# First loads in another order, MLP weight copies in the middle stage, and no barrier between the middle stage and the MLP

**Trace summary.** The page is one execution under the profiler, slowest core; times in us unless marked ns, Lnnn a source line. Parts: engine busy times, 40 slices in busy tenths (PEclk is TensorE's granted clock), DMA queues, the critical chain, the costliest instruction groups (busy, mean ns, idle before and its releaser), DMA issues.

```text
span 3607.8 us, 76553 instructions; the slowest of 8 cores (3584.6 to 3607.8 us)
## 1 busy us (share of the span) xinstructions
PE 3222.2 (89%) x27840; PEld 1836.3 (51%) x27900; DVE 1279.6 (35%) x1964; ACT 1914.0 (53%) x2341; POOL 843.6 (23%) x768
## 2 busy tenths in 40 slices
PE   1799998827889999999999999964999999999998
PEld 1444444413434445454445455433667667676675
DVE  1554444403624453554535535440212112122121
ACT  0355555514579999899998998701222222122221
POOL 2534443301201110211211101131222222222222
PEclk9999999968989999999999999986999999999999
DMA  9425438992151121210211202027111111011110
GB/s 172 117 65 91 95 81 121 141 64 57 68 176 54 36 73 42 67 60 31 73 43 60 71 19 85 25 83 239 42 48 59 36 53 59 31 59 40 50 59 24
DMA packets 114626, 258.66 MB, mean 72 GB/s; under 512 B 18784, under 2 KB 59872, under 8 KB 108384
## 3 DMA queue, kind: packets, MB, share of 16 engines
q1 hardware_dynamic: 93760, 207.61, 20.3%
q0 software_dynamic: 20512, 46.14, 11.5%
HBM read 221.19 MB, written 103.83 MB: 90 GB/s over the span
## 4 chain that ended last, share of the span: by engine, by line
PE 78%; ACT 5%; DMA 5%; issue 4%; SPq 3%; DVE 2%; POOL 1%; ACTq 0%; DVEq 0%; POOLq 0%
PE PS L1549 32%; PE PS L1905 30%; PE PS L934 14%; ACT P L1657 3%; DMA xt<-xs 2%; ACT PT L1109 1%; SPq L1455 1%; SPq L1461 1%; DMA xt<-xp 1%; DMA GF<-gf 1%; PE PS L1056 1%; DMA skn<-ident 1%; PE PS L1621 1%; DVE hT L1161 0%; SPq L2031 0%
## 5 line engine op out<-in xcount | busy, mean ns | idle before, releaser
L1657 ACT ACTIVATE P<-PS 128x1024 bf16<-128x1024 f32 x1152 | 1131.6, 1029 | 118.1 <-PE PS L1549 88.4
L1549 PE MATMUL PS<-P,VA 64*128 64x512 bf16 x4608 | 678.0, 377 | 2.9 <-ACT P L1657 0.8
L1905 PE MATMUL PS<-h,W 128*128 128x256 bf16 x5120 | 567.8, 274 | 55.7 <-ACT rl L1955 34.8
L1905 PEld LDWEIGHTS PS<-h,W 128*128 128x128 bf16 x5120 | 503.0, 98 | 121.3 <-issue 56.1
L1905 PE MATMUL PS<-W,UT 128*128 128x512 bf16 x2500 | 549.4, 379 | 3.2
L1955 ACT ACTIVATE rl<-PS 128x512 f32<-128x512 f32 x320 | 190.8, 597 | 587.9 <-PE PS L1905 537.4
L1549 PE MATMUL PS<-QT,KTA 64*128 64x512 bf16 x2304 | 451.3, 378 | 18.9 <-DMA QT<-QTD 9.8
L1109 ACT ACTIVATE PT<-PS 128x1024 bf16<-128x1024 f32 (+3 forms) x400 | 330.7, 841 | 247.3 <-PE PS L934 243.7
L1905 PEld LDWEIGHTS PS<-W,UT 128*128 128x128 bf16 x2560 | 250.2, 98 | 298.0
L1549 PEld LDWEIGHTS PS<-P,VA 64*128 64x128 bf16 x4608 | 256.8, 94 | 213.1 <-issue 29.3
L1549 PE MATMUL PS<-h,wG 64*128 64x512 bf16 x2560 | 360.9, 376 | 4.4 <-DVE mm L1678 2.4
(11 more groups left out here) (136 smaller groups left out, 3532.2 us busy)
## 6 DMA issues: line engine op xcount, KB each, us to landing
X<-x SPq DMA_DIRECT2D x40, 512.0 KB, 3.6
x<-X SPq DMA_DIRECT2D x20, 1024.0 KB, 7.4
xt<-xs SPq DMA_DIRECT2D x32, 512.0 KB, 5.7
xr<-xs SPq DMA_DIRECT2D x32, 512.0 KB, 5.0
ys<-x SPq DMA_DIRECT2D x32, 512.0 KB, 3.0
HT<-hT SPq DMA_DIRECT2D x10, 1024.0 KB, 8.5
h<-HT SPq DMA_DIRECT2D x10, 1024.0 KB, 7.0
HT<-hm SPq DMA_DIRECT2D x10, 1024.0 KB, 3.9
```

What stands on the lines that cost most here:

```text
L1549: return e.matmul(out, lhsT=l, rhs=r, start=first, stop=last, skip_group_check=True)
L1657: e.activation(out=P2[u % N_P2][:, :, :].rearrange("p h q -> p (h q)"), in_=pair2(b), func=AF.Exp, scale=0.125).then_inc(exp2, 1)
L1905: return e.matmul(out, lhsT=l, rhs=r, start=first, stop=last, skip_group_check=True)
```

**Old kernel.**

| what | value |
| --- | --- |
| time, median of 3 runs (lowest, highest) | 3905.96 us (3605.98, 4136.73) |
| the profiled execution's own time | 3609.35 us |
| its span (slowest of 8 cores) | 3607.8 us |
| PE busy | 3222.2 us (89%) |
| ACT busy | 1914.0 us (53%) |
| DVE busy | 1279.6 us (35%) |
| POOL busy | 843.6 us (23%) |
| chain that ended last: PE, ACT, DMA, issue, sync queue | 78%, 5%, 5%, 4%, 3% |

**Computes.**

```python
def layer(x, c, ...):
    sh1, sc1, g1, sh2, sc2, g2 = modulation(c, w_mod, b_mod)
    h = rmsnorm(x, n1) * (1 + sc1) + sh1
    aq, ak, av, bq, bk, bv, ga, gb = split(h @ w_in)          # 1024 -> 4352
    a_o = attention(rope(norm(aq)), [ctx_ak, rope(norm(ak))], [ctx_av, av])   # bidirectional
    b_o = neighbourhood_attention(bq, bk, bv, ctx_bk, ctx_bv, nat_bias)
    m = (sigmoid(ga) * (a_o @ w_br_a) + sigmoid(gb) * (b_o @ w_br_b)) @ w_out
    x = x + g1 * m
    h2 = rmsnorm(x, n2) * (1 + sc2) + sh2
    x = x + g2 * (square(relu(h2 @ w1)) @ w2)                 # 1024 -> 4096 -> 1024
    return rmsnorm(x, final_norm_g)
```

**Modification.**

1. First loads: four x tiles are fetched at once instead of two (two of them into buffers used later, `LR` and `st2`), the first tile's groups run in another order, the bias table comes in four parts with a semaphore each, and context, `w_a` and `w_mod2` loads are issued later.
2. The eight MLP weight copies are issued by GpSimd in the middle stage, one per tile; the others start at step 6 instead of 12.
3. The end-of-stage waits ahead of the MLP are gone. W1 and W2 are split in quarters, the buffers of stages 2 and 3 are laid out so that those which share an address are freed early, and each MLP load or operation waits for the stage 2 work that frees its memory.

```diff
+        if i == 0:
+            seq = [("BK", 0, 0), ("BK", 0, 1), ("BQ", 0, 0), ("BQ", 0, 1), ("CX", 0, 0), ("CX", 0, 1), ("VQ", 0, 0),
+                   ("KV", 0, 0), ("VQ", 0, 1), ("VQ", 0, 2), ("T", 1, 0), ("KV", 0, 1), ("VQ", 0, 3), ("T", 1, 1), ("QT", 0, 0)]
...
@@ first stage, GpSimd
-            w1v = w1.rearrange("(c p) n -> p c n", p=128)
-            w2v = w2.rearrange("(c p) n -> p c n", p=128)
-            for q in range(4):
-                copies.append((W1d[q, :, :, :], w1v[:, :, q * 1024:(q + 1) * 1024]))
-            for q in range(4):
-                copies.append((W2d[q, :, :, :], w2v[:, q * 8:(q + 1) * 8, :]))
...
-                    e.dma_start(out=BTb[:, :], in_=btab[:, :]).then_inc(bias_ld, 16)
+                    for j in range(4):
+                        cols = slice(2304 * j, 2304 * (j + 1))
+                        e.dma_start(out=BTb[:, cols], in_=btab[:, cols]).then_inc(bias_ld[j], 16)
+                    e.dma_start(out=wm[:, :, :, :].rearrange("p a c n -> p (a c n)"), in_=w_mod2[0, :, :]).then_inc(wm_ld, 16)
...
-                    if n >= 12 and n_copy < len(copies):
+                    if n >= 6 and n_copy < len(copies):
...
@@ first stage, sync
-            for k in range(2):
-                e.dma_start(out=xt[k][:, :], in_=xrows(k * 128, 128)).then_inc(x_ld[k], 16)
+            for k in range(4):
+                e.dma_start(out=x_in(k)[:, :], in_=xrows(k * 128, 128)).then_inc(x_ld[k], 16)
...
@@ middle stage, GpSimd
+            copies = [(W1d[q, :, :, :], w1v[:, :, q * 1024:(q + 1) * 1024]) for q in range(4)]
+            copies += [(W2d[q, :, :, :], w2v[:, q * 8:(q + 1) * 8, :]) for q in range(4)]
...
+                    if s == 0 and n < 8:
+                        o, src = copies[n]
+                        e.dma_start(out=o, in_=src).then_inc(w_copy2, 16)
...
@@ MLP
-        def start3(e):
-            e.wait_ge(end_pe, 2)
-            e.wait_ge(end_act, 2)
-            e.wait_ge(end_dve, 2)
-            e.wait_ge(end_pool, 2)
-            e.wait_ge(end_sp, 2)
...
+        def mlp_in_0(e):
+
+            e.wait_ge(value2, N_UNIT)
+            e.wait_ge(w_copy2, 16 * 8)
+            e.dma_start(out=W1[0][:, :, :], in_=W1d[0, :, :, :]).then_inc(w1_ld[0], 16)
+            e.wait_ge(hm_st, 16 * 3)
+            load_h3(e, 0)
+
+        def mlp_in_1(e):
+
+            e.wait_ge(fill2, g2idx[("B", 7, 7)] + 1)
+            for q in range(1, 4):
+                e.dma_start(out=W1[q][:, :, :], in_=W1d[q, :, :, :]).then_inc(w1_ld[q], 16)
+            e.dma_start(out=W2[1][:, :, :], in_=W2d[1, :, :, :]).then_inc(w2_ld[1], 16)
+            e.wait_ge(evict_b, 80)
+            e.dma_start(out=W2[2][:, :, :], in_=W2d[2, :, :, :]).then_inc(w2_ld[2], 16)
+            e.wait_ge(mt_ready, 80)
+            e.dma_start(out=W2[3][:, :, :], in_=W2d[3, :, :, :]).then_inc(w2_ld[3], 16)
...
@@ MLP, VectorE
-            start3(e)
-            e.wait_ge(g3_ld, 48)
+            e.wait_ge(value2, N_UNIT)
...
+                    if n == 0:
+                        e.wait_ge(g3_ld, 48)
+                        e.wait_ge(x1_half, 80)
```

More of the change, by code:

```diff
@@ L215, in after @@
             n = j[0][1]
[L216 to L220, removed]
+            k = n + 4 if n < 2 else n + 2
+            if n not in (2, 3) and k < 40:
+                self.sp(end, "XL", k)
+                self.done[("XL", k)] = end + 6.0
+                self.job("act", ("N", k), 1.25, [("XL", k), ("T", k // 4 - 1, 1)], 1, ("N", k))
         elif kind == "EV":
@@ L323, in score_ready @@
             deps.append(self.ev("BK", u.key // 4, u.j // 2))
-            deps.append(("BIAS",))
+            deps.append(("BIAS", u.j))
         elif u.kind == "pb":
@@ L352, in make @@
         for x in range(8):
[L353 to L356, removed]
+            self.done[("WM", x)] = 14.0 + 6.0 * (x // 2)
+        self.done[("WM", 8)] = 90.0
+        self.done[("CTX",)] = 50.0
+        for kind, t in (("BK", 38.0), ("BQ", 44.0), ("VQ", 60.0), ("KV", 60.0)):
             self.done[(kind,)] = t
-        for n in range(2):
-            self.done[("XL", n)] = 8.0 + 3.0 * n
+        for n in range(4):
+            self.done[("XL", n)] = 8.0 + 5.0 * n
             self.job("act", ("N", n), 1.25, [("XL", n)], 1, ("N", n))
@@ L498, in piece_of_group @@
             self.job("dve", ("MOD1",), 0.4, [("EV", g)], 0, ("MOD1",))
-            self.done[("BIAS",)] = now + 40.0
+            for j in range(4):
+                self.done[("BIAS", j)] = now + 32.0 + 4.0 * j
             self.job("pool", ("BL",), 1.0, [("M", 0, 7)], 0, ("BL",))
@@ L637, in make @@
                             self.sp(self.now, "QL", hd + 4)
+                        if hd == 63:
+                            self.sp(self.now, "MW", 0)
                         acc = None
@@ L689, in piece_of_merge @@
                 self.done[("HL", n + 2)] = now + 8.0
+            if x == 7 and n == 9:
+                self.sp(now + 3.0, "MW", 1)
         elif kind == "O":
@@ L809, in build @@
         w_copy = sem("w_copy")
+        w_copy2 = sem("w_copy2")
         plan1 = Order1().make()
@@ L852, in build @@
         VP = sbuf(s1, "VP", [128, 4, 192], BF16)
-        LS = sbuf(s1, "LS", [128, 512], F32)
-        RS = sbuf(s1, "RS", [128, 512], F32)
+        LR = sbuf(s1, "LR", [128, 1024], F32)
+        LS, RS = LR[:, 0:512], LR[:, 512:1024]
         ao = [sbuf(s1, "ao%d" % k, [128, 512], BF16) for k in range(2)]
-        stg = [sbuf(s1, "stg%d" % k, [128, 512], F32) for k in range(2)]
+        st2 = sbuf(s1, "st2", [128, 1024], F32)
+        stg = [st2[:, k * 512:(k + 1) * 512] for k in range(2)]
         wm = sbuf(s1, "wm", [128, 2, 8, 128], BF16)
@@ L877, in build @@
         VP2 = BTb[:, 2560:3328].rearrange("p (t n) -> p t n", t=4)
-        x_ld = [sem("x_ld%d" % k) for k in range(2)]
+        x_ld = [sem("x_ld%d" % k) for k in range(4)]
         rope_ld = [sem("rope_ld%d" % k) for k in range(4)]
@@ L882, in build @@
         wB_ld = [sem("wB_ld%d" % k) for k in range(3)]
-        wm_ld, ctx_ld, wA_ld, bias_ld, gq_ld = [sem(x) for x in ("wm_ld", "ctx_ld", "wA_ld", "bias_ld", "gq_ld")]
+        wm_ld, ctx_ld, wA_ld, gq_ld = [sem(x) for x in ("wm_ld", "ctx_ld", "wA_ld", "gq_ld")]
+        bias_ld = [sem("bias_ld%d" % j) for j in range(4)]
         fill_done, fill_half1, evicted = sem("fill_done"), sem("fill_half1"), sem("evicted")
@@ L899, in build, with x_in @@
         vp_set = sem("vp_set")
+        def x_in(n):
+            return (xt[0], xt[1], LR, st2)[n] if n < 4 else xt[n % 2]
         def pair1(b):
@@ L945, in free1 @@
                     e.wait_ge(evicted, was[1] + 1)
-            e.wait_ge(ones_set, 3)
+            e.wait_ge(ones_set, 4)
             halves = 0
@@ L958, in p1_pe @@
                         e.wait_ge(evicted, gidx[("BK", u.key // 4, u.j // 2)] + 1)
-                        if loc_no[n] == 0:
-                            e.wait_ge(bias_ld, 16)
+                        if u.i == 0:
+                            e.wait_ge(bias_ld[u.j], 16)
                     elif u.kind == "pb":
@@ L1095, in p1_act @@
                     n = st[1]
-                    e.wait_ge(x_ld[n % 2], 16 * (n // 2 + 1))
-                    if n >= 4:
+                    if n < 4:
+                        e.wait_ge(x_ld[n], 16)
+                    else:
+                        e.wait_ge(x_ld[n % 2], 16 * (n // 2))
                         e.wait_ge(fill_done, gidx[("T", n // 4 - 1, 1)] + 1)
-                    e.activation(out=xn[n % 4][:, :], in_=xt[n % 2][:, :], func=AF.Square, scale=1.0 / 32.0,
+                    e.activation(out=xn[n % 4][:, :], in_=x_in(n)[:, :], func=AF.Square, scale=1.0 / 32.0,
                                  accum_out=stx[:, n, 0:1]).then_inc(x_sq, 1)
@@ L1129, in p1_dve @@
             e.memset(VP[:, :, 64:128], 1.0).then_inc(ones_set, 1)
+            e.wait_ge(ld_const, 16 * 5)
+            e.tensor_copy(out=idb[:, :], in_=skn[0][:, :]).then_inc(ones_set, 1)
             n_sv = 0
@@ L1348, in p1_pool @@
                     e.wait_ge(x_rstd, n + 1)
-                    e.tensor_scalar(out=xn[n % 4][:, :], in0=xt[n % 2][:, :], scalar1=stx[:, n, 2:3], scalar2=1.0,
+                    e.tensor_scalar(out=xn[n % 4][:, :], in0=x_in(n)[:, :], scalar1=stx[:, n, 2:3], scalar2=1.0,
                                     op0=ALU.mult, op1=ALU.mult).then_inc(xn_ready, 1)
+                    if n == 0:
+                        e.wait_ge(ones_set, 3)
+                        e.dma_start(out=ckt[:, :], in_=ctk[:, :]).then_inc(ctx_ld, 16)
+                        vbv = ctvb.rearrange("p (a e d) -> p a e d", e=2, d=64)
+                        vav = ctva.rearrange("p (a e d) -> p a e d", e=2, d=64)
+                        for h in range(2):
+                            o = VB[:, 0:4, :, 128 * h:128 * h + 64].rearrange("p t j d -> p (t j) d")
+                            e.dma_start(out=o, in_=vbv[:, :, h, :]).then_inc(ctx_ld, 16)
```

(104 more changed lines are left out.)

50 lines of the change are left out of this document (5 added, 45 removed).

**After the run.** Faster: a run takes 2.4% less time than it did.

The kernel after took 3520.43 us (median; 3518.29 to 3523.33 in four runs). Compared with the kernel before, the ratio is 0.976, with a 95% interval of 0.9736 to 0.9783; the median of before above holds runs in which a die ran at a lower clock, and this ratio leaves them out. The span of the profiled execution fell from 3607.8 to 3519.9 us, by 87.9 us. The forecast was 3450 us, between 3395 and 3535: the measured time lies in that range, but the gain is little more than half of the one forecast.

What follows compares the result with a forecast made beforehand. PE starved by transfers and a barrier were taken to bound the kernel. 15 + 85 + 55 - 10 = 145 us off 3608 gave about 3463, the clock some 15 more: 3450 us, between 3395 and 3535 8 times in 10.

Steps and rivals of the forecast that it cites:

- The hole in the first stage: First stage: without the MLP copies, 70 us of held sync queue and 15 us of x waits come back, 85 us.
- charged 10 us to the middle stage: Middle stage: the eight copies now run beside attention, with many transfers but a light load; a cost of 10 us.
- the way to slower: Middle stage: each of eight moved copies holds sync queue 30 to 44 us, 3750 us results; slower by over 2%: 0.03.
- The join itself: Last boundary, middle stage to MLP: PE goes on at 2424, reaching the same point near 2460, some 55 us earlier.
- The first loads: Kernel start: four x tiles first and earlier scores win half of PE's 30 idle us, 15 us.
- The clock: Whole kernel: denser PE work keeps the clock up where it sank at each gap, some 15 us more.

**Why the forecast direction was right and the gain little more than half as large.**

**The outcome and its cause.** The change made the kernel 2.4% faster, 3607.8 to 3519.9 us in the profiled executions. Two things did it. With the MLP weight copies moved out of the first stage and nothing else changed, that stage ended 74.4 us earlier (1001.9 to 927.5 us, medians over the cores). With the end-of-stage waits ahead of the MLP taken away, the stretch from the middle stage's last transpose to the end took 1122.8 us and not 1178.7. Then 35 to 40 us were lost again: 25.6 to 30.7 us in the middle stage, most of it since the MLP weight loads went into the sync queue ahead of the last residual rows, and by single profiles 8 to 12 us in the first stage, since its other weight copies started at step 6 and not at 12. The forecast was a gain of some 158 us.

**The hole in the first stage: size nearly right, partly by luck.** The prediction took 85 us back from the copies' departure. The move alone gave 74.4. But the size was read off the wrong rows: it counted 29.80 and 43.88 us of a standing sync queue as time in which TensorE had nothing. The chain has a third piece between them and the x tile's landing behind them, and TensorE still worked during most of the first (13.88 of the 20 us from 720 to 740). Its real idle time was 84 us of 740 to 830 us:

```profile
746.41 16.16 SPq L1455
...
808.12 20.50 DMA xt<-xp
...
740.00:830.00 90.00, 6.15 (x37) 2.52 (x37) 0.00 (x0) 2.27 (x4) 0.00 (x0) 0.52 1.88 76
```

The prediction also blamed the copies alone. Writing the same four gain-row stores as runs of eight values, with all copies in place (and the values permuted by it), shortened the stage by 72.1 us and the whole kernel to a ratio of 0.9808 (0.9788 to 0.9827). So the hole needed both: 4096 single float32 values on the hardware queue and the casting copies on the software queue. The DMA view of the kernel before, in the 100 us behind the issue of these stores, shows both queues filling the engines (packets, MB, share; the share adds up the times of packets and can pass 100%):

```profile
DMA packets 7387, 6.67 MB, mean 67 GB/s; under 512 B 4172, under 2 KB 4275, under 8 KB 7362
...
q0 software_dynamic: 3144, 6.32, 110.4%
q1 hardware_dynamic: 4237, 0.28, 75.4%
```

The hardware queue moved 0.28 MB in 100 us, in 4237 packets. The Trainium skill, "DMA: Bandwidth & Descriptors", section "Queues, rings and completion order", says that each DMA engine goes round the queues with work and switches only between packets. The two rows fit it: packets of both queues passed in similar numbers, 3144 and 4237, so the small ones would have waited behind large ones. They do not prove it, since no view shows the order of the packets.

**The missed step: the other copies' earlier start.** The prediction named no cost for it. Once the gate weights' copies, 2 MB each, started at step 6, they met x tile loads, and ScalarE waited 18.5 us for one tile. Starting them at step 12 in the otherwise new kernel brought this to 1.7 us and the ratio to 0.9719 (0.9696 to 0.9743), from 0.976 (0.9736 to 0.9783). Between kernels on the same chip whose first stages differ in this start, the stage cost 8.2 us more (942.8 - 934.6), and 12 us with the old first loads (939.5 - 927.5). One and the same first stage took 935.3 to 945.5 us in three profiles, so the wait is shown, and its price only roughly.

**The missed step: what the early MLP loads delay.** The prediction charged 10 us to the middle stage, for the copies. With the old waits ahead of the MLP the new kernel's middle stage took 1.7 us more than before (1413.8 - 1412.1), and 11.7 us more when only the copies were moved, on another chip; so that charge was fair, and the way to slower that it named, 30 to 44 us of standing queue for each moved copy, did not come. What it left out is the loads that the join itself pulls forward. At 2340.88 to 2344.65 us the sync queue issued six weight loads of 2 MB, at 2353.05 the residual rows of the last tile, and those landed 31.20 us later; with the old waits, and no weight loads ahead of them, such loads landed in 4.2 to 5.9 us. Residual add, norm and transposes all hang on them. With the weight loads behind these rows the wait ahead of the transposes fell from 33.88 to 11.14 us, though 12.5 us of it came back as a longer last stretch, with a wait for W2 in it. The same section of that page says that an engine consumes a ring's descriptors in order, and the trace agrees: the rows issued 8 us behind 12 MB of weights took 31.20 us.

**The join itself: right.** Forecast 55 us; the stretch from the last transpose to the end became 57.2 us shorter against before (1180.0 to 1122.8). The 256 first-layer matmuls of the first half tile took 28.15 us, at 35 estimated.

**The first loads: mis-sized.** The prediction gave them 15 us, half of the idle time between 60 and 120 us. TensorE was busy 32.17 us there and not 30.00. Putting the first loads back changed the first stage by 4 us, which single profiles can't tell from nothing. The DMA engines were saturated before and after (share 1.18 and 1.13 from 60 to 90 us). TensorE did more from 30 to 60 us (14.74 us busy, against 3.55) but less from 60 to 90 (8.66, against 12.73), there at a granted clock of 0.66 and not 1.00; by 150 us it was 18 matmuls ahead, of 674.

**The clock: no separate gain seen.** The prediction added 15 us for a better clock on top of the waits. The mean granted clock rose only from 0.967 to 0.973, and TensorE's busy time did not fall (3222.2 to 3232.1 us). What the clock gave is inside the times of the three stages given here. The 28.15 us in place of 35 may be part of it: the granted clock around those matmuls was 0.97, and 0.91 around those before from which the 35 was worked out.

Together, in medians over the cores, the kernel after against the one before: first stage -56.4 us where 100 were forecast (85 for the hole, 15 for the first loads), middle stage +32.4 where 10 were, last stretch -57.2 where 55 were, and no separate 15 for the clock.

**What to carry to other kernels.**

When a stage starves behind bulk copies, look at what the other queue carries at that moment: four small stores in single values, rewritten as short runs, took 69 us off the kernel before, where the whole change took 88. (The rewritten stores permuted the gains; a kernel that keeps the result must also read them in the new order, and that was not built.) When a barrier is replaced by early loads, list what else still has to pass through the same queue, since 12 MB of prefetch put in front of a 0.5 MB load on the critical path cost some 23 us of the 57 that the join won, and moving it behind that load gave back only some 9. Here starting copies earlier was no gain, as the running stage's own loads needed the same DMA engines.

**What the chip showed that I had not expected.**

Four stores of 4 KB each, written in single float32 values, took 49.3 to 100.9 us to land beside casting copies. Even without any copy beside them they filled the DMA engines. The DMA view of the kernel with the MLP copies moved alone, 690 to 735 us, in 40 slices:

```profile
DMA  0000000742599999989999099499979969999787
GB/s 0 0 0 0 7 15 0 7 3 1 1 1 1 26 10 4 15 7 17 42 15 18 0 27 32 15 32 33 58 52 88 59 30 60 44 67 51 58 58 69
```

The stores were issued from 696.9 to 699.2 us. Almost all engines are busy, and mostly move under 60 GB/s; a 1 MB store and two 0.5 MB loads issued at 710 and 712 us took some 29 us to land. As runs of eight the same bytes landed in 10.5 to 17.5 us, with the copies still running.

Two causes of one hole need not share it: without the copies 74.4 us went, with packed stores 72.1 us, and they can't both be added to the 84 us of idle time. Whether packed stores would take more off the kernel after was not tried; those 29 us, which the kernel with the copies moved still waits, speak for it.
